# Reordering the first loads of an eight-core hybrid attention layer

## The edit

Loads of the key phase are issued in another order, and two waits and the work behind them move with the loads.

```
@@ SP
                 sp.dma_start(key_tokens(t), a["x_keys"][t]).then_inc(xk_loaded[t % NX], 16)
                 if t == 0:
-                    sp.dma_start(wckR[:], a["w_ck"]).then_inc(ck_loaded, 16)
-                if t == 1:
-                    sp.dma_start(wkwR[:], a["w_kw"]).then_inc(kw_loaded, 16)
+                    sp.dma_start(wckR[:, 0:4], a["w_ck"][:, 0:4]).then_inc(ck_loaded, 16)
+                    sp.dma_start(wckR[:, 4:8], a["w_ck"][:, 4:8]).then_inc(ck_rest_loaded, 16)
                 if t == 3:
                     sp.dma_start(xq[:].rearrange("p k s n -> p k (s n)"), a["xq"]).then_inc(xq_loaded, 16)
+                    sp.dma_start(gkv[:], a["g_kv"].to_broadcast([P, CL])).then_inc(c_loaded, 16)
+                if t == 6:
                     for dst, src in SMALL:
                         sp.dma_start(dst[:], src).then_inc(c_loaded, 16)
-                    sp.dma_start(gkv[:], a["g_kv"].to_broadcast([P, CL])).then_inc(c_loaded, 16)
-                    sp.dma_start(ukR, a["w_uk"]).then_inc(c_loaded, 16)
-                    sp.dma_start(uvR, a["w_uv"]).then_inc(c_loaded, 16)
-                    sp.dma_start(wpF[:], a["w_pool"]).then_inc(c_loaded, 16)
+                if t == 9:
+                    sp.dma_start(ukR, a["w_uk"]).then_inc(cw_loaded, 16)
+                    sp.dma_start(uvR, a["w_uv"]).then_inc(cw_loaded, 16)
+                    sp.dma_start(wpF[:], a["w_pool"]).then_inc(cw_loaded, 16)
+                    sp.dma_start(wkwR[:], a["w_kw"]).then_inc(kw_loaded, 16)
@@ ScalarE
-                if t == 5:
-                    act.wait_ge(c_loaded, 16 * NCONST)
+                if t == 11:
+                    act.wait_ge(cw_loaded, 48)
                     A.activation(uvH[:], uvR, ACT.Copy).then_inc(small_hi, 1)
@@ VectorE
             dve.wait_ge(ck_loaded, 32)
             for k in range(KT):
+                if k == 4:
+                    dve.wait_ge(ck_rest_loaded, 16)
                 ins = V.tensor_scalar(wckR[:, k], wckR[:, k], gm[:, k:k + 1], None, ALU.mult)
@@ VectorE
-                if t == 3:
-
+                if t == 5:
                     dve.wait_ge(c_loaded, 16 * NCONST)
+                if t == 11:
+
+                    dve.wait_ge(cw_loaded, 48)
                     for h in range(H):
                         r = slice(DH * (h % 2), DH * (h % 2) + DH)
                         ins = V.tensor_scalar(ukF[r, h // 2], ukR[r, h // 2], DH ** -0.5 * 2.0 ** (h + 1), None, ALU.mult)
```

More of the change, by code:

```diff
@@ L192, in program @@
         ps = ctx.enter_context(nc.psum_tensor("ps", [P, 8, 512], F32))
+        ck_rest_loaded, cw_loaded = sem("ck_rest_loaded"), sem("cw_loaded")
         c_loaded, xq_loaded, ck_loaded, kw_loaded = sem("c_loaded"), sem("xq_loaded"), sem("ck_loaded"), sem("kw_loaded")
@@ L435, in program @@
                  (cw, a["conv_w"]), (cb, a["conv_b"])]
-        NCONST = len(SMALL) + 4
+        NCONST = len(SMALL) + 1
         @block.sync
```

## What the kernel has to compute

```python
h = rmsnorm(x, g_mix)                       # 2048 x 1024
proj = h @ w_in                             # q | c_raw | q_idx | k_idx | w_idx | u_pool
c = rmsnorm(c_raw, g_kv)                    # latent of every token: keys and values
q_lat = einsum("bshd,hdc->bshc", q, w_uk)   # queries taken to the latent
score = sum over heads of w_idx * relu(q_idx . k_idx)   # then top 256 of the admissible keys
o = einsum("bshc,hcd->bshd", softmax(q_lat . c) c, w_uv)
x = x + concat(o, pool(u_pool) @ w_pool) @ w_o
x = x + (silu(conv(h2 @ w_up)) ...) @ w_down;  y = rmsnorm(x, g_final)
```

## Where the time went without the edit

| | |
|---|---|
| median of 3 runs | 617.31 us (616.85 to 619.09) |
| profiled execution | 618.94 us, of which span of the slowest core (core 5) 617.2 us |
| spans of the eight cores | 605.4 to 617.2 us |
| TensorE matmul busy (core 5) | 539.7 us (87%) |
| VectorE busy | 462.8 us (75%) |
| ScalarE busy | 325.5 us (53%) |
| GpSimd busy | 122.5 us (20%) |
| moved by DMA | 59.85 MB, mean 97 GB/s |

### Profiler output for the unedited kernel

How to read it: one execution, slowest core, us unless ns; L and a number is a source line. 1 busy time by engine, 2 the same in 40 slices (tenths; PEclk the granted TensorE clock), 3 DMA queues, 4 the chain that set the end, 5 groups by cost and what they waited for, 6 DMA issues and landing times.

```text
span 617.2 us, 10026 instructions; the slowest of 8 cores (605.4 to 617.2 us)
## 1 busy us (share of the span) xinstructions
PE 539.7 (87%) x3717; PEld 473.8 (77%) x3717; DVE 462.8 (75%) x1009; ACT 325.5 (53%) x588; POOL 122.5 (20%) x131
## 2 busy tenths in 40 slices
PE   3887999969959864799899998999999999999994
PEld 3887986547738642687678887999999999999993
DVE  3499688988997998798867765637677777777784
ACT  2364437866414764356446654636455555555544
POOL 1000000004415650004000002622233322333300
PEclk9998999989988995799999998789999999999998
DMA  7964021002202400002100001543465655656301
GB/s 236 274 232 134 1 102 34 1 36 70 69 35 70 171 1 1 1 1 60 44 1 1 1 1 36 161 139 122 168 194 182 191 164 192 202 176 187 119 1 69
DMA packets 18336, 59.85 MB, mean 97 GB/s; under 512 B 2800, under 2 KB 3696, under 8 KB 18160
## 3 DMA queue, kind: packets, MB, share of 16 engines
q1 hardware_dynamic: 18288, 59.22, 29.8%
HBM read 58.17 MB, written 1.05 MB: 96 GB/s over the span
## 4 chain that ended last, share of the span: by engine, by line
PE 61%; DVE 27%; ACT 5%; issue 3%; DMA 3%; SPq 1%; DVEq 0%; ACTq 0%
PE ps L592 10%; PE ps L594 10%; PE ps L593 10%; DVE junk L1532 6%; PE ps L976 3%; PE ps L975 3%; PE ps L974 3%; PE ps L859 3%; DMA xq<-in_xq 3%; PE ps L876 2%; PE ps L877 2%; PE ps L682 2%; PE ps L624 2%; DVE above L1550 2%; DVE prob L1762 2%
## 5 line engine op out<-in xcount | busy, mean ns | idle before, releaser
L624 PE MATMUL ps<-wckR,xraw 128*128 128x192 f32 x256 | 50.1, 355 | 17.8 <-DVE wckR L1376 10.7
L624 PEld LDWEIGHTS ps<-wckR,xraw 128*128 128x128 f32 x256 | 46.3, 209 | 18.1 <-issue 15.7
L876 PE MATMUL ps<-pt,cL 128*128 128x256 f32 x192 | 53.0, 309 | 7.4 <-DVE pt L1773 7.4
L1229 ACT ACTIVATE pt<-ps 128x512 fp32r<-128x512 f32 x48 | 28.7, 598 | 49.4 <-PE ps L859 49.4
L511 POOL TENSOR_TENSOR wL<-wraw,wH 128x1024 fp32r<-128x1024 f32 x13 | 31.4, 2429 | 105.1 <-DVE scB L1664 56.1
L765 PEld LDWEIGHTS ps<-junk,identB 128*128 128x128 bf16 x512 | 31.4, 100 | 23.5 <-DVE junk L1532 20.4
L877 PE MATMUL ps<-pt,cH 128*128 128x256 f32 x192 | 48.7, 287 | 0.0
L765 PE MATMUL ps<-junk,identB 128*128 128x128 bf16 x512 | 36.4, 224 | 13.3 <-DVE junk L1532 12.9
L1773 DVE TENSOR_TENSOR pt<-ps,pt 128x512 fp32r<-128x512 f32 x48 | 33.1, 689 | 17.5 <-ACT pt L1229 17.2
L511 POOL TENSOR_TENSOR wT<-rawK,wT 128x1024 fp32r<-128x1024 f32 x8 | 19.9, 2492 | 125.3 <-ACT wT L1019 94.2
L876 PEld LDWEIGHTS ps<-pt,cL 128*128 128x128 f32 x192 | 37.7, 197 | 8.8 <-DVE pt L1773 8.0
(11 more groups left out here) (378 smaller groups left out, 1729.7 us busy)
## 6 DMA issues: line engine op xcount, KB each, us to landing
rawK<-in_w_up SPq DMA_DIRECT2D x25, 512.0 KB, 4.5
wraw<-in_w_up SPq DMA_DIRECT2D x19, 512.0 KB, 4.4
xraw<-in_x_keys SPq DMA_DIRECT2D x16, 512.0 KB, 8.2
wraw<-in_w_in SPq DMA_DIRECT2D x12, 512.0 KB, 3.3
rawK<-in_w_down SPq DMA_DIRECT2D x12, 512.0 KB, 4.1
wraw<-in_w_down SPq DMA_DIRECT2D x10, 512.0 KB, 4.2
wraw<-in_w_o SPq DMA_DIRECT2D x4, 512.0 KB, 3.7
rawK<-in_w_o SPq DMA_DIRECT2D x4, 512.0 KB, 8.2
```

Of the source, the lines that this page charges most:

```text
L624: ins = T.matmul(key_bank(t), key_tokens(t)[:, k], wckR[:, k], start=(k == 0), stop=(k == KT - 1))
L876: T.matmul(out, cL[:, t], both, start=(t == 0), stop=False)
```

## On the chip

The edit hardly moved the run time (-0.47%).

The changed kernel took 0.9953 of the time of the kernel before, with a 95% interval of 0.9931 to 0.9974, over executions made alternately on the same chips: 2.9 us less of 617 (by the interval 1.6 to 4.3). The prediction said 4.0 us less, 613.3 with a range of 610.8 to 617.8, and gave 0.55 to "faster by over 0.5%"; at 0.47% the time fell just inside the no-change band, inside the range.

The account below looks back on a forecast made before the run. The prediction took core 5's key phase to be bound by the xq load, then VectorE, then TensorE from tile 12 on. Terms of 1.1 (xq) and 2.9 (ukF) summed to 4.0 us, giving 613.3 us, range 610.8 to 617.8.

Parts of the forecast that it names:

- What bounds the start: Key phase on core 5: a chain of the xq load, then VectorE, then TensorE from tile 12 on.
- The term of `xq`, 1.1 us: Load queue: with w_kw behind tile 9, xq lands 1.1 us earlier on core 5; ends kept 0 and 1.5.
- The term of `ukF`, 2.9 us: VectorE: moving the eight ukF instructions from t = 3 to t = 11 takes 2.9 us off its chain before tile 12.
- It fits with 0.2 us to spare: VectorE after t = 11: last fold ready at 68.5 us with ukF there, TensorE wants it at 68.7.
- Core 4's kind: Rival: cores like core 4 gain only 0.8 us; if such a core is usually slowest, 616.5 us; chance 0.10.
- Key tiles 4 to 6, costed at nothing: Load order: tile 4 lands near 22.8 us, ahead of the constants; gain 0, since late tiles did not affect VectorE's chain.
- The waits costed at nothing: Added and moved waits for constants, key tiles 7 to 10 and streamed weights cost 0; nearest, tile 7, has about 1.5 us.
- The split at 0: w_ck load in two halves: TensorE can start some 1.4 us earlier, but nothing comes of it; costed at 0.
- the rival of a fixed cost: Rival: the second half of w_ck puts xq back by 2.0 us, giving 615.3 us; chance 0.03.
- The slower rival: Rival: xq lands later behind key tiles; at 27.5 us the kernel takes 620.4, slower by over 0.5%; chance 0.08.
- Sum: Core 5: 1.1 + 2.9 = 4.0 us gained, median 613.3 us; chance 0.50 for a gain of 3.2 to 5.0.
- xq lands no earlier: Rival: xq's slowest engine is bound by the other seven cores' loads; gain 2.9 us, 614.4; chance 0.14.

Follow-up runs that it names:

- e8: Changed kernel with separate waits for g_kv and constants, xq and g_kv behind tile 1, constants behind tile 8; index start 83.7 us against 86.1, no time ratio.
- e2: Kernel before with only VectorE's eight ukF instructions moved from t = 3 to t = 11; ratio 1.0007 (0.9982 to 1.0032).
- e3: Kernel before with only ScalarE's uvH, and so GpSimd's uvL, moved from t = 5 to t = 11; ratio 0.9983 (0.9952 to 1.0013).
- e6: Changed kernel with ukF on ScalarE and eight unused scratch products on TensorE between tiles 11 and 12; index start 83.8 us against 86.1, no time ratio.
- e4: Changed kernel with w_ck loaded in one piece again; index start 86.2 us against 86.1, no time ratio.
- e11: Changed kernel with the ten small constants issued right behind xq and g_kv, ahead of key tiles 4 to 6; index start 85.4 us against 86.1, no time ratio.

## Afterwards

### Why the prediction was right and where not

- **What bounds the start:** right. The chain was `xq`, then VectorE, then TensorE from tile 12, and moving its links moved the index start: the landing in e8, VectorE's part in e2 and e3, TensorE's tile 12 in e6. Behind it every kernel needs the same 18.46 us to the index scores.
- **The term of xq, 1.1 us:** mechanism right, size too large: 0.7 us on the mean of the cores, 0.8 over all profiles. The 21.42 of core 5 was a late landing of that one execution; the other seven had 18.5 to 19.4. That core's `xq` moved by 2.9 us and core 4's by nothing, which is arrival scatter and not the change.
- **The term of ukF, 2.9 us:** nearly right in size (b fell by 2.7), wrong in what it was. 1.86 us were `ukF`; the other 0.8 to 1.0 was VectorE held up beside GpSimd's `uvL`, on core 5 within `ukF`, on six cores within a fold. Since both moved together the sum came out, by luck; for e2 it would not have. At t = 11 `uvL` costs hardly anything: it lies beside instructions that read PSUM.
- **"It fits with 0.2 us to spare":** the way of reckoning was right, the size and the conclusion were not. With `ukF` at 1.86 us instead of 2.9 VectorE's last fold is ready 1.0 us earlier than the 68.5 supposed, counted from the landing: 47.2 us after `xq` on core 4, against 48.2. So a core with a slow tile 12 has about 1 us to spare (core 3: c = 18.1 against VectorE's 17.26). But where TensorE had run tile 12 at full speed before (c = 15.7 on cores 1, 2, 4 and 6), VectorE became the bound, 17.26, and 1.6 us went back.
- **Core 4's kind:** the rival "the gain stays with core 5's kind" gave such a core 0.8 us; core 4 gained 0.9 of index start (86.39 to 85.45). The size was luck. It was to be 1.1 from the landing less some 0.4 in the chain behind; the landing gave nothing on core 4, and the chain behind became 0.9 shorter. The chance of 0.10 was too low, because core 5 stood out by its landing and by the stretch behind the index start, not by its kind.
- **Key tiles 4 to 6, costed at nothing:** wrong for cores 1 and 6. There the late loads did reach VectorE's chain before, as waits for ScalarE's squares of the late tiles and on core 6 also for `w_pool` and for TensorE's sum: b was 34.2 and 35.2, 0.4 and 1.5 us over the other six, some 0.2 on the mean of eight. These 0.2 are in the 2.7.
- **The waits costed at nothing:** wrong for one. The constants were put at 29 us; on core 3 they landed at 30.9, since their ten issues behind three key tiles took SP until 23.9, and two cores waited 0.7 us, 0.2 on the mean. Key tile 7 was squared at 32.45 after a wait of 0.75 us on core 3, without effect. The streamed weights were no problem.
- **The split at 0, and the rival of a fixed cost:** right to go by the row. The Trainium skill (DMA: Bandwidth & Descriptors, "Anatomy of one DMA") puts about 2.0 us of fixed cost on each DMA, for loads that GpSimd issues; these are issued by SP. In e4 one load more was no queue time at all (18.6 against 18.7). The same section of the Trainium skill says that the fixed cost is dominated by completion latency and not by setup, and that a second load costs the queue nothing fits with it.
- **The slower rival:** no sign of it. `xq` did not land later behind bulk loads.
- **Sum:** 0.7 + 2.7 - 0.7 = 2.7 us against 4.0, and the time, 2.9, is below the 3.2 to 5.0 that the sum had as its own range. It equals the 2.9 of the rival "xq lands no earlier" by chance: `xq` did land earlier. By the prediction's own sign the first L682 was to move by 4.0 us; it moved by 6.9 on core 5 and by 0.9 on core 4. The step that failed is that one core's chain, with one late landing and one slow tile, stood for all eight.

### What to carry to other kernels

When the time is the slowest of several cores, read the same stretch on every core before you price an edit, and use the mean of the stretch, not the core that happened to be last; a late landing, a slow tile or a slow stretch far behind the edit can pick that core. Before you believe a small difference in that mean, see how far it scatters between kernels that do the same there. Work that is moved off a chain must be counted again where it lands, once with the engine beside it slow and once fast. Put weights that are needed late behind the tiles that are needed now, give each wait the one load that it needs, and ask which queued instructions the last small load stands behind.

### What the runs showed of the hardware

- A VectorE fold of 128x256 with both operands in SBUF took 1.38 to 1.40 us instead of 0.42 beside a GpSimd subtraction of 128x512 (1.27 to 1.48 us), on all eight cores of e2. At another place, beside VectorE instructions of 0.68 us that read PSUM, the same subtraction left them at 0.68, and held up one of 0.17 us by 0.17.
- The idle time before tile 12 does not alone tell its clock: after 3.49 to 3.51 us of it the tile took 2.84 us on some cores and 4.3 to 5.46 on others, and after 1.78 to 2.95 us both occurred as well. After 1.4 us or less it took 2.84 or 2.76 on all undisturbed cores.
- Ten issues of small loads took SP 15.5 us with key tiles 4 to 6 (1.6 MB) queued between them and `xq`, a single one up to 4.16 us; the same ten took 10.5 us without these tiles in the kernel before, and 11.0 in e11.
